# One layer of attention and a mixture of experts: the loop over pairs of experts shifted by one pair

**Trace summary.** How to read it: one execution, slowest core, us unless ns; L and a number is a source line. 1 busy time by engine, 2 the same in 40 slices (tenths; PEclk the granted TensorE clock), 3 DMA queues, 4 the chain that set the end, 5 groups by cost and what they waited for, 6 DMA issues and landing times.

```text
span 1018.5 us, 11652 instructions
## 1 busy us (share of the span) xinstructions
PE 961.3 (94%) x4851; PEld 423.1 (42%) x4851; DVE 285.9 (28%) x537; ACT 133.6 (13%) x200; POOL 15.1 (1%) x17
## 2 busy tenths in 40 slices
PE   8999999999998998989899898989899898999996
PEld 8988443434342342424243242424334342434332
DVE  5963531322222113112122212212211311222123
ACT  6634200000101000000001000000100000010002
POOL 0500000000000000000000000000000000000000
PEclk9999999999999899989999999999989998999998
DMA  9678999999999999999999999999999999999994
GB/s 353 220 329 365 411 426 420 431 426 431 430 434 432 428 429 430 423 430 435 427 432 432 429 431 427 430 436 434 431 429 426 429 432 431 433 427 432 425 425 200
DMA packets 26903, 419.63 MB, mean 412 GB/s; under 512 B 4228, under 2 KB 4888, under 8 KB 8920
## 3 DMA queue, kind: packets, MB, share of 16 engines
q1 hardware_dynamic: 26832, 419.15, 97.0%
q10 hardware_dynamic: 40, 0.01, 0.0%
HBM read 418.11 MB, written 1.05 MB: 412 GB/s over the span
## 4 chain that ended last, share of the span: by engine, by line
PE 55%; DMA 40%; DVE 3%; ACT 1%; issue 0%; SPq 0%; DVEq 0%
PE ps L1008 53%; DMA raw<-in_w_gu 37%; DMA raw<-in_w_down 3%; DVE woutl L736 1%; PE ps L1277 1%; PE ps L1332 1%; ACT sm L552 0%; PE ps L1019 0%; PE ps L1118 0%; DVE biased L931 0%; DVE mxs L753 0%; DVE sm L748 0%; DMA cst<-in_consts 0%; PE ps L1172 0%; DVE acc L987 0%
## 5 line engine op out<-in xcount | busy, mean ns | idle before, releaser
L1008 PE MATMUL ps<-raw,xT 128*64 128x512 f32 x2032 | 471.3, 614 | 44.4 <-DMA raw<-in_w_gu 44.0
L1008 PEld LDWEIGHTS ps<-raw,xT 128*64 128x64 f32 x2032 | 142.9, 141 | 344.2 <-issue 283.5
L1008 PE MATMUL ps<-raw,actT 128*64 128x512 f32 x1024 | 232.3, 595 | 0.9 <-DMA raw<-in_w_down 0.7
L1008 PEld LDWEIGHTS ps<-raw,actT 128*64 128x64 f32 x1024 | 70.5, 137 | 134.8 <-issue 129.4
L931 DVE TENSOR_TENSOR biased<-ps,biasT 128x1024 f32<-128x1024 f32 x32 | 39.2, 1225 | 294.7 <-PE ps L1277 294.7
L618 ACT ACTIVATE gu<-ps 128x1024 f32<-128x1024 f32 x32 | 32.8, 1025 | 526.1 <-PE ps L1008 526.1
L948 DVE TENSOR_TENSOR acc<-ps,acc 128x512 f32<-128x512 f32 x60 | 38.9, 687 | 175.8 <-PE ps L1008 175.8
L832 DVE TENSOR_TENSOR xT<-ps,gT 128x512 f32<-128x512 f32 x32 | 22.1, 692 | 166.0 <-PE ps L1008 165.8
L1008 PE MATMUL ps<-ysc,dispT 64*128 64x512 f32 x256 | 65.5, 613 | 0.0
L1008 PEld LDWEIGHTS ps<-disp,h 128*128 128x128 f32 x512 | 58.4, 192 | 12.4 <-issue 12.2
L1008 PE MATMUL ps<-disp,h 128*128 128x128 f32 x512 | 61.7, 278 | 0.2 <-DVE disp L826 0.2
(11 more groups left out here) (162 smaller groups left out, 445.6 us busy)
## 6 DMA issues: line engine op xcount, KB each, us to landing
raw<-in_w_gu SPq DMA_DIRECT2D x55, 4096.0 KB, 33.4
raw<-in_w_down SPq DMA_DIRECT2D x62, 2048.0 KB, 31.4
raw<-in_w_gu SPq DMA_DIRECT2D x16, 2048.0 KB, 12.3
win<-in_w_in SPq DMA_DIRECT2D x16, 512.0 KB, 14.0
wout<-in_w_out SPq DMA_DIRECT2D x4, 1024.0 KB, 9.4
raw<-in_w_down SPq DMA_DIRECT2D x4, 1024.0 KB, 36.1
early<-in_w_gu SPq DMA_DIRECT2D x1, 2048.0 KB, 11.5
raw<-in_w_gu SPq DMA_DIRECT2D x2, 1024.0 KB, 8.4
```

Of the source, the lines that this page charges most:

```text
L1008: return pe.matmul(out_, lhsT, rhs, start=start, stop=stop, skip_group_check=shared)
```

**Starting point.**

| | before |
|---|---|
| time, median of 3 runs | 1019.84 us (1019.28 to 1020.33) |
| span of the profiled execution | 1018.5 us |
| TensorE matmul busy | 961.3 us (94%) |
| VectorE busy | 285.9 us (28%) |
| ScalarE busy | 133.6 us (13%) |
| weight and other loads, share of 16 DMA engines | 97.0% |
| code loads | 31 packets, 0.47 MB, 0.2% |
| bytes moved | 419.63 MB, mean 412 GB/s |

**Reference program.**

```python
def moe_ffn(h, w_router, b_router, w_gu, b_gu, w_down, b_down):
    t = h.reshape(B * S, D)
    ...
    out = jnp.zeros((B * S, D), jnp.float32)
    for e in range(N_EXPERTS):
        gu = jnp.dot(t, w_gu[e], preferred_element_type=jnp.float32) + b_gu[e].astype(jnp.float32)
        gate = jnp.minimum(gu[:, :D_EXPERT], SWIGLU_LIMIT)
        lin = jnp.clip(gu[:, D_EXPERT:], -SWIGLU_LIMIT, SWIGLU_LIMIT)
        act = gate * jax.nn.sigmoid(SWIGLU_ALPHA * gate) * (lin + 1.0)
        y = jnp.dot(act.astype(h.dtype), w_down[e], preferred_element_type=jnp.float32) + b_down[e].astype(jnp.float32)
        out = out + combine[:, e:e + 1] * y
    return out.reshape(B, S, D).astype(h.dtype)
```

**Change tried.** On both engines one pair stands ahead of the loop as straight code after the change, and two stand behind it. The loop starts with the second pair of a group of three, and runs four times. The biases of `w_down` are added in the scatter of pair 14 in place of that of pair 13.

```diff
@@ -435,12 +435,11 @@
             sp.wait_ge(bdown_zeroed, 1)
             for h in range(2):
                 sp.dma_start(bdown[h * SLOTS:h * SLOTS + E, :], b_down[0, :, h * 512:(h + 1) * 512]).then_inc(bdown_loaded, 16)
-            for third in range(3):
-                iteration(0, third)
-            with sp.Fori(1, triples) as j:
-                for third in range(3):
-                    iteration(j, third)
-            iteration(triples, 0)
+            iteration(0, 0)
+            with sp.Fori(0, triples) as j:
+                iteration(j, 1)
+                iteration(j, 2)
+                iteration(j + 1, 0)
             iteration(triples, 1, small_next=last_loaded)
             iteration(triples, 2, last=True)
             sp.wait_ge(unit_used, number(triples, 2) * ITER_U + PRE_U)
@@ -1379,13 +1378,11 @@
 
             iteration(None, 0, False, first=True, pieces=second_loaded)
             iteration(0, 0, False, pieces=fourth_loaded)
-            iteration(0, 1, False)
-            iteration(0, 2, False)
-            with pe.Fori(1, triples) as j:
-                for third in range(3):
-                    iteration(j, third, False)
-            iteration(triples, 0, False, biases=True)
-            iteration(triples, 1, False)
+            with pe.Fori(0, triples) as j:
+                iteration(j, 1, False)
+                iteration(j, 2, False)
+                iteration(j + 1, 0, False)
+            iteration(triples, 1, False, biases=True)
             iteration(triples, 2, True, pieces=last_loaded)
             pe.wait_ge(outputs_ready, triples * 6 + 9)
             last_scatter(1, 0)
```

**After the run.** New time over old: 1.0015, so close to no change.

The changed kernel takes 1021.42 us (median of 21 runs, 1020.30 to 1022.75), the kernel before 1019.94 us in the same runs (1018.95 to 1020.49). The ratio is 1.0015, with a 95% interval of 1.0010 to 1.0021: about 1.5 us slower. The profiled execution of after has a span of 1019.1 us, that of before 1018.5 us.

What follows compares the result with a forecast made beforehand. Weight loads were taken to bound the kernel from about 300 us on. Bias work of 2 to 3 us, less perhaps 1.6 us of late loading, summed to about 0.6 us: 1020.4 us, between 1017.8 and 1023.0.

Steps and rivals of the forecast that it cites:

- the lean to slower: Whole kernel: no change that counts, leaning to slower; slower by over 0.2% was given 0.25, faster by over 0.2% 0.19.
- 2 to 3 us for the biases: Ahead of the last pair: 2 to 3 us of bias work come in, with only one pair left to make it up.
- 1.6 us back for a late load: Pair 13, load step of 60.00 us: perhaps 1.6 us of late loading go away when the biases leave.
- the price by pitch: Bias product's 8 records in pair 13's step of 56: 1.9 us at the neighbours' pace, the rest being slower pace.
- the straight code and the loop's trips: Around the loop: three straight pairs fewer and one more trip, neither on the path; jumps hide in some 4 us spare.
- The way to the other side: Behind the loop: late step goes, biases are hidden in the new place, less code fetched; about 1017.5 us, faster 0.19.

**Why the prediction was right and where it was wrong.**

The time lay inside the range forecast, and the lean to slower was right. The forecast added two terms of opposite sign, 2 to 3 us for the biases and 1.6 us back for a late load that was to go with them (that makes 0.4 to 1.4 us, of which it named 0.6 us). Both effects were there, and a late load did go. But it went for another reason than the forecast gave, and the first term is made up of other pieces; that the sum came near is in part luck.

The main cause of the slower time is the place of the down biases. With the biases moved to pair 14 alone the kernel took 1023.48 us, 3.6 us over before; in the changed kernel, moving them from pair 14 to pair 1 gave 2.97 us back (1021.42 to 1018.45 us). In pair 14 they come behind TensorE's last wait of over 4 us for weights, and from there to the end TensorE had no wait for weights left: the chain holds it alone from 914.40 to 995.39 us. With the product doubled in that place the kernel took another 3.2 us, about as much as the step itself grew (16.56 to 19.99 us). In pair 13 the wait at the start of pair 14 swallowed the work: it was 1.24 us long with the biases in pair 13, and 4.36 us with the biases moved to pair 14 and nothing else changed. With the loop of before, the biases in pair 13 and in pair 1 took 1019.88 and 1020.17 us.

- The prediction said that the bias product would come in ahead of the last pair with little room to make it up, and counted 2 to 3 us of work. The place was right. The step that failed is the price by pitch, 8 x 11.24 / 48 = 1.9 us for the 8 records, with the rest of a step of 17.42 us put down to a slower pace. Pair 14's first step took 16.56 us with the biases and 12.77 us without them: 3.79 us, of which 0.7 us filled waits that are there without them. The pitch of 11.24 / 48 is that of records that start in pairs (in the kernel before the 16 ahead of the scatter within 0.007 us of each other, the 8 of the scatter within 0.014 us), and with the biases only eight of a scatter's 12 records do: the first scatter took 3.74 us (919.68 to 923.42 us) where that without biases took 1.93 us (919.53 to 921.46 us). This difference is not the clock, which was granted at 0.97 to 1.00 from 918 us on. The kernel before had the same scatter in pair 13, 3.73 us from 863.02 to 866.75 us, so the price could have been read there.
- A second piece of the slower time stood in no sum. With the biases out of pair 13, TensorE waited 4.19 us in the changed kernel ahead of pair 14 and not 1.24 us, and the granted clock behind that wait was 0.50 where it had been 1.00. The first 16 records of pair 14 took 5.35 us in the changed kernel and 3.65 us in the kernel before: 1.70 us.
- The prediction put the step of 60.00 us between two loads down to the biases, and so let perhaps 1.6 us of late loading go with them. The size was right, 60.00 us before and 58.5 us after the change, and the cause wrong. With the biases in pair 1 and the loop of before, a step of 60.01 us was there; with the biases moved to pair 14 alone, one of 59.94 us.
- The prediction said that the straight code and the loop's trips do not lie on the path. That is wrong, and is the larger miss: the shift gains 2.06 us with the biases in pair 14 (1023.48 to 1021.42 us) and 1.72 us with them in pair 1 (1020.17 to 1018.45 us). It comes from TensorE's code: with SyncE's loop put back the changed kernel stayed at 1021.29 us, with TensorE's put back it took 1023.66 us and had its step of 60.02 us again. In the kernel before no code of TensorE was loaded between 480.7 and 861.3 us, the loop's second and third trip (506.20 to 856.88 us) among it; then the straight code behind the loop came in packets of 16 KB, and the first three each put one engine about 1.5 us back (from 3.71 to 5.27, from 2.86 to 4.41 and from 3.10 to 4.58 us behind the load's first increment). The weight loads took 100.4% of the 16 engines' time from 500 to 850 us, and TensorE went on 0.04 us after a load's last increment (856.84 and 856.88 us). So a packet cost nothing on an engine with time to spare, as the second and third, and its whole 1.55 us on the one that ended last, as the first. In all four kernels with the loop of before on TensorE, the last of a load's 16 increments moved with the first packet behind the loop, from 3.7 to 4.1 us behind the first increment to 5.3 to 5.6 us. In all four with the shifted loop that packet met another engine, and the last increment moved by under 0.2 us.
- The way to the other side that the prediction named, a late step that comes from the code behind the loop, is what happened to the loop; the half of it that failed is that the biases would be hidden in the new place. With the biases out of the way in pair 1, the shifted loop did take 1018.45 us, against 1017.5 us named there.

The sum, by medians: moving the biases costs 3.6 us with the loop of before, the clock's part and the filled waits included, and the shift gives 2.1 us back: 1.5 us, as measured. Of the 2.1 us the late step is 1.55 us. For the other 0.5 us the profiles, one execution each, point to the clock: the first 16 records of pair 14 took 5.98 and 6.62 us in the two kernels with TensorE's loop of before and the biases in pair 14, and 5.35 us with the shifted loop. That is not settled; single runs of the changed kernel lie between 1020.30 and 1022.75 us.

Why it is the 21st packet of code that meets the engine that ends last can be read from the increments. In the kernel before, the 13th to the 20th packet (285.5 to 480.7 us) each put an engine back by about 1.5 us that none of these had met: the 14th one from 1.30 to 2.85 us behind the load's first increment, the 15th one from 1.62 to 3.12 us. The 21st is the first that comes to one of these eight again, and this one goes beyond all others, from 3.71 to 5.27 us. The 22nd and 23rd take on those of the 14th and 15th, from 2.86 to 4.41 and from 3.10 to 4.58 us. The shifted loop has only 16 packets up to its end, and in after the 17th to 19th came to engines that the 13th to 16th had left alone: the 17th moved one from 2.16 to 3.70 us, level with the last, the 18th one from 2.37 to 3.91 us, the 19th one from 1.87 to 3.42 us. The durations of the packets also repeat after eight: from the 9th in the kernel before 1107, 1086, 1016, 1016, 1079, 1066, 1061, 1099 ns, then 1100, 1086, 1018, 1018. A kernel with the same code and another number of packets ahead of the loop was not tried.

**What to carry to other kernels.**

In the kernel bound by its loads here, the bias product in pair 13, with a wait of 1.24 us for a load still to come, took no more time than in pair 1 (1019.88 and 1020.17 us); in pair 14, behind the last long wait (4.36 us), it cost 3.6 us (1023.48 us). Look for the last such wait, and put one-time work well ahead of it. A step between loads that is longer in one place and for good need not come from the work that stands there, as the step of 60.00 us, which was 59.94 us with the biases gone from it: move that work away and see whether the step goes. Code that is loaded beside such loads can cost time too: a packet of 16 KB cost nothing or 1.55 us here, by whether it put back the increment that came last. A wait that work fills can also be one behind which the granted clock would have been low, as here (1.00 behind a wait of 1.24 us, 0.50 behind one of 4.19 us); look at both before work is moved away from it.

**What was not expected of the hardware.**

- A packet of 16 KB of code put one DMA engine about 1.5 us back (2.16 to 3.70, 3.97 to 5.52), although at a sixteenth of the 430 GB/s from 500 to 850 us, 27 GB/s, its bytes are 0.6 us by estimate. A packet of 8 KB of code on queue 14 put one back by half as much, 0.73 us (1.47 to 2.20, at 890.6 us in the kernel before). Where the rest comes from is open.
- The increments keep their distance: the last of the 16 increments came 3.5 to 4.1 us after the first in every kernel from 500 to 850 us, and changed by at most 0.28 us there.
- The code of the loop's three pairs was not loaded again in the kernel before: no packet of TensorE's code came from 500 to 850 us, where pairs 7 to 12 run. The chain shows no wait of TensorE for code behind the loop either, but the weight loads behind the first packet there landed 1.55 us late.
